# One layer's input projection: float32 groups replaced by split float32r passes, with the output gate in a sweep of its own

### What is the reference?

```python
# x (1024 tokens x 1024), ctx (256 x 1024): ten tiles of 128 tokens
mod_x = (silu(c) @ w_mod + b_mod); mod_c = (silu(c_ctx) @ w_mod + b_mod)
sh1, sc1, g1, sh2, sc2, g2 = split(mod_x, 6)        # csh1, csc1, ... from mod_c
hx = modulate(rms_norm(x, norm1_g), sh1, sc1)       # h * (1 + scale) + shift
hc = modulate(rms_norm(ctx, norm1_g), csh1, csc1)
px = split_cols(hx @ w_in, IN_SPLITS)               # w_in: 1024 x 2224
pc = split_cols(hc @ w_in, IN_SPLITS)
# IN_SPLITS: latent q 384, latent kv 256, rope key 32, mLSTM q 256, k 256, v 512, output gate 512, gates 16
# q, mLSTM q and the output gate are used for x alone; all is float32
```

### Which lines change?

The projection's first pass takes its keys, values and gates in float32r: weights and activations are each rounded to a high part (ScalarE) and a remainder (VectorE), and three passes are summed in PSUM, high by high, high by low and low by high. The products for the queries, the modulation and the latents stay float32. The output gate leaves the second pass and becomes a sweep of its own over the eight x tiles, between the passes, also in split float32r; its weights are loaded during the first pass, and the latents' weights after it. In the first pass the queries and the modulation move behind the keys and values. In the second, the latents of tile t + 1 are started before tile t is done, with the query latents in alternating banks. Rows of x are requested one tile ahead, in front of the modulation weights.

```diff
-                    sp.dma_start(m.wA[:, k, 256:1024], w_in_src[k][:, C_MQ + 256:C_O]).then_inc(m.s_wA[k], 16)
+                    sp.dma_start(m.wKV[:, k, :], w_in_src[k][:, C_MK:C_MK + 512]).then_inc(m.s_wA[k], 16)
+                    sp.dma_start(m.wVG[:, k, 0:256], w_in_src[k][:, C_MK + 512:C_O]).then_inc(m.s_wA[k], 16)
                     if k == KD // 2:
                         sp.dma_start(m.x1[:, :], csrc[1]).then_inc(m.s_x[1], 16)
                 w_all = a["w_in"].rearrange("l (k p) n -> p (l k) n", p=P)
-                sp.dma_start(m.wA[:, :, 1024:1040], w_all[:, :, C_G:]).then_inc(m.s_wA[KD], 16)
-                sp.dma_start(m.wA[:, :, 0:256], w_all[:, :, C_MQ:C_MQ + 256]).then_inc(m.s_wA[KD + 1], 16)
+                sp.dma_start(m.wVG[:, :, 256:272], w_all[:, :, C_G:]).then_inc(m.s_wA[KD], 16)
+                sp.dma_start(m.wMQ[:, :, :], w_all[:, :, C_MQ:C_MQ + 256]).then_inc(m.s_wA[KD + 1], 16)
 
             @block.gpsimd
...
+        wOh = m.at("w_ogate_hi", [P, KD, 512], F32R, m.wA_at)
+        wOl = m.at("w_ogate_lo", [P, KD, 512], F32R, m.W)
+        wKVh = m.at("w_kv_hi", [P, KD, 512], F32R, m.W + 16384)
+        wKVl = m.at("w_kv_lo", [P, KD, 512], F32R, m.wA_at)
+        wVGl = m.at("w_vg_lo", [P, KD, 272], F32R, m.wA_at + 16384)
+        wVGh = [m.at("w_vg_hi0", [P, KD // 2, 272], F32R, m.W + 32768), m.at("w_vg_hi1", [P, KD // 2, 272], F32R, o_lat + 16384)]
+        assert m.W + 32768 + 4352 <= m.wA_at and o_lat + 16384 + 4352 <= m.W
+        xh = [m.at(f"hx_hi{j}", [P, KD, P], F32R, SB0 + 4608 + 8192 + 4096 * j) for j in range(2)]
+        xl = m.at("hx_lo", [P, KD, P], F32R, m.R1 + 32768)
+        sxh = [m.at(f"sweep_hi{j}", [P, KD, P], F32R, m.wA_at + (25088 if j else 16384)) for j in range(2)]
+        sxl = [m.at(f"sweep_lo{j}", [P, KD, P], F32R, m.wA_at + (25088 if j else 16384) + 4096) for j in range(2)]
+        QB = (0, 2)
         hx = [m.at(f"hx{t}", [P, KD, P], F32, m.R1 + 4096 * t if t < 8 else m.R1 + 32768 + 4 * KEYS + 4096 * (t - 8)) for t in range(NT)]
         after_hx = m.R1 + 32768 + 4 * KEYS + 8192
...
 
-                pool.wait_ge(s_vg, NT)
...
+                sp.wait_ge(m.s_xn0, 1)
+                sp.dma_start(xt[TC % 2][:, :], xsrc[0]).then_inc(m.s_x[TC % 2], 16)
                 for t in range(TC, NT):
                     u, j = t - TC, t % 2
-                    sp.wait_ge(m.s_xn0, 1) if t == TC else sp.wait_ge(s_xn, t - 1)
-                    sp.dma_start(xt[j][:, :], xsrc[u]).then_inc(m.s_x[j], 16)
+                    if t + 1 < NT:
+                        sp.wait_ge(s_xn, t)
+                        sp.dma_start(xt[1 - j][:, :], xsrc[u + 1]).then_inc(m.s_x[1 - j], 16)
                     if u:
                         sp.wait_ge(s_mu, u)
                     sp.dma_start(wm[:, :, :], wm_src[:, :, u * 512 + M_G1:u * 512 + M_G1 + 512]).then_inc(s_wm, 16)
                     if u < KD // 2:
                         for k in range(2 * u, 2 * u + 2):
-                            sp.dma_start(m.wB[:, k, 0:C_MQ], w_in_src[k][:, 0:C_MQ]).then_inc(s_wB, 16)
-                            sp.dma_start(m.wB[:, k, C_MQ:], w_in_src[k][:, C_O:C_G]).then_inc(s_wB, 16)
+                            sp.dma_start(m.wO[:, k, :], w_in_src[k][:, C_O:C_G]).then_inc(s_wO, 16)
                     if u:
                         store(u - 1, 1 - j)
+                sp.wait_ge(s_vg, NT)
+                for k in range(KD):
+                    sp.dma_start(m.wL[:, k, :], w_in_src[k][:, 0:C_MQ]).then_inc(s_wB, 16)
                 store(TX - 1, 1)
                 for j in range(2):
...
+                def hx_hi(t):
+                    act.wait_ge(s_hxa, t + 1)
+                    act.wait_ge(s_hxd, t + 1)
+                    if t > 1:
+                        act.wait_ge(s_vg, t - 1)
+                    act.activation(xh[t % 2][:, :, :], hx[t][:, :, :], ACT.Copy).then_inc(s_xh, 1)
+
+                def sweep_hi(u):
+                    if u == 0:
+                        act.wait_ge(s_vg, NT)
+                    elif u == 1:
+                        act.wait_ge(s_mu, TX)
+                    else:
+                        act.wait_ge(s_o, u - 1)
+                    act.activation(sxh[u % 2][:, :, :], hx[u + TC][:, :, :], ACT.Copy).then_inc(s_sh, 1)
+
                 act.sem_inc(s_rstd, 1)
                 hx_copy(0)
+                hx_hi(0)
+                for k in range(KD):
+                    act.wait_ge(m.s_wA[k], 32)
+                    act.activation(wKVh[:, k, :], m.wKV[:, k, :], ACT.Copy).then_inc(s_wh, 1)
+                    act.activation(wVGh[k // 4][:, k % 4, 0:256], m.wVG[:, k, 0:256], ACT.Copy).then_inc(s_wh, 1)
+                    if k == 1:
+                        x_stats(1)
+                act.wait_ge(m.s_wA[KD], 16)
+                for e in range(2):
+                    act.activation(wVGh[e][:, :, 256:272], m.wVG[:, 4 * e:4 * e + 4, 256:272], ACT.Copy).then_inc(s_wh, 1)
                 for t in range(NT):
                     x = t >= TC
+                    if t and t + 1 < NT:
+                        x_stats(t + 1)
...
+                    else:
+                        act.wait_ge(s_kv, NT)
+                        act.wait_ge(s_wO, 16 * KD)
+                        for c in range(4):
+                            act.activation(wOh[:, 2 * c:2 * c + 2, :], m.wO[:, 2 * c:2 * c + 2, :], ACT.Copy).then_inc(s_oh, 1)
+                    act.wait_ge(s_vg, t + 1)
+                    act.activation(m.vaug[:, t, 2:4, 0:MV], PS[:, 3, 0:256].rearrange("p (h n) -> p h n", h=2), ACT.Copy)
+                    act.activation(m.g16[:, t, :], PS[:, 3, 256:272], ACT.Copy).then_inc(s_evg, 1)
+                    if t + 1 == NT:
+                        sweep_hi(0)
                     if x:
                         act.wait_ge(s_mu, t - TC + 1)
...
+
+                for u in range(TX):
+                    if u + 1 < TX:
+                        sweep_hi(u + 1)
+                    if u == 0:
+                        act.wait_ge(s_mr, TX)
+                    act.wait_ge(s_o, u + 1)
+                    act.activation(m.og[:, u, :], PS[:, u % 2, :], ACT.Copy).then_inc(s_eo, 1)
 
                 for t in range(NT):
...
+                def hx_lo(t):
+                    dve.wait_ge(s_xh, t + 1)
+                    if t:
+                        dve.wait_ge(s_vg, t)
+                    dve.tensor_tensor(xl[:, :, :], hx[t][:, :, :], xh[t % 2][:, :, :].bitcast(F32), ALU.subtract).then_inc(s_xl, 1)
+
+                def sweep_lo(u):
+                    dve.wait_ge(s_sh, u + 1)
+                    dve.tensor_tensor(sxl[u % 2][:, :, :], hx[u + TC][:, :, :], sxh[u % 2][:, :, :].bitcast(F32), ALU.subtract).then_inc(s_sl, 1)
+
                 dve.sem_inc(s_xn, 1)
                 hx_copy(0)
+                hx_lo(0)
+                for k in range(KD):
+                    dve.wait_ge(s_wh, 2 * k + 1)
+                    dve.tensor_tensor(wKVl[:, k, :], m.wKV[:, k, :], wKVh[:, k, :].bitcast(F32), ALU.subtract).then_inc(s_wl, 1)
+                    dve.wait_ge(s_wh, 2 * k + 2)
+                    dve.tensor_tensor(wVGl[:, k, 0:256], m.wVG[:, k, 0:256], wVGh[k // 4][:, k % 4, 0:256].bitcast(F32), ALU.subtract).then_inc(s_wl, 1)
+                    if k == 3:
+                        x_norm(1)
+                for e in range(2):
+                    dve.wait_ge(s_wh, 2 * KD + e + 1)
+                    dve.tensor_tensor(wVGl[:, 4 * e:4 * e + 4, 256:272], m.wVG[:, 4 * e:4 * e + 4, 256:272],
+                                      wVGh[e][:, :, 256:272].bitcast(F32), ALU.subtract).then_inc(s_wl, 1)
                 for t in range(NT):
                     u, j = t - TC, t % 2
+                    if t and t + 1 < NT:
+                        x_norm(t + 1)
                     if t + 1 < NT:
-                        x_norm(t + 1)
                         hx_copy(t + 1)
+                    dve.wait_ge(s_kv, t + 1)
+                    dve.tensor_copy(m.mk[:, t, :], PS[:, 2, 0:256])
+                    dve.tensor_copy(m.vaug[:, t, 0:2, 0:MV], PS[:, 2, 256:512].rearrange("p (h n) -> p h n", h=2)).then_inc(s_ekv, 1)
+                    if t + 1 < NT:
+                        hx_lo(t + 1)
+                    else:
+                        for c in range(4):
+                            dve.wait_ge(s_oh, c + 1)
+                            dve.tensor_tensor(wOl[:, 2 * c:2 * c + 2, :], m.wO[:, 2 * c:2 * c + 2, :], wOh[:, 2 * c:2 * c + 2, :].bitcast(F32),
+                                              ALU.subtract).then_inc(s_ol, 1)
+                        sweep_lo(0)
                     if u >= 0:
                         if u == 0:
                             dve.wait_ge(s_bm, 64)
...
+                def group(t, w, bank, lo, hi, signal):
+                    for k in range(KD):
+                        mm = pe.matmul(PS[:, bank, 0:hi - lo], hx[t][:, k, :], w[:, k, lo:hi], start=(k == 0), stop=(k == KD - 1))
+                    mm.then_inc(signal, 1)
+
```

(94 more changed lines are left out.)

### Where does the old version spend its time?

The page is one execution under the profiler, slowest core; times in us unless marked ns, Lnnn a source line. Parts: engine busy times, 40 slices in busy tenths (PEclk is TensorE's granted clock), DMA queues, the critical chain, the costliest instruction groups (busy, mean ns, idle before and its releaser), DMA issues.

```text
span 2524.3 us, 34308 instructions
## 1 busy us (share of the span) xinstructions
PE 2417.2 (96%) x11998; PEld 1641.0 (65%) x11998; DVE 1552.5 (62%) x1873; ACT 1052.3 (42%) x1340; POOL 520.5 (21%) x490
## 2 busy tenths in 40 slices
PE   6999998999997958999999999999999999999998
PEld 3775565455555845766766768777768668667775
DVE  1113437667765775877877867556545445449997
ACT  1221224354553214555655645324323323327774
POOL 0000023365667020211211211100110110101121
PEclk8999999999998978999999999999999999999999
DMA  7630013000012365978978879689888978979995
GB/s 293 217 126 1 27 52 114 4 8 3 4 53 72 125 235 183 321 251 301 319 245 309 318 243 332 229 328 372 304 295 326 312 249 328 311 248 386 382 387 199
DMA packets 239890, 556.13 MB, mean 220 GB/s; under 512 B 27585, under 2 KB 31074, under 8 KB 238690
## 3 DMA queue, kind: packets, MB, share of 16 engines
q1 hardware_dynamic: 224144, 508.44, 56.2%
q0 software_dynamic: 12832, 46.27, 6.9%
q10 hardware_dynamic: 2834, 0.36, 0.1%
HBM read 519.66 MB, written 35.36 MB: 220 GB/s over the span
## 4 chain that ended last, share of the span: by engine, by line
PE 57%; DMA 1%; DVE 1%; issue 1%; ACT 1%; POOL 0%; DVEq 0%; ACTq 0%; POOLq 0%
PE PS L2161 29%; PE PS L2175 14%; PE PS L2156 6%; PE PS L2170 3%; DMA acc_dram<-y,idxs 1%; PE PS L2121 1%; PE PS L2132 1%; PE PS L2146 1%; PE PS L2251 1%; ACT wh L2303 1%; DVE wl L2410 0%; PE PS L2142 0%; PE PS L2259 0%; PE PS L2262 0%; DVE hid L2428 0%
## 5 line engine op out<-in xcount | busy, mean ns | idle before, releaser
L2410 DVE TENSOR_TENSOR wl<-w,wh 128x2048 fp32r<-128x2048 f32 x312 | 713.5, 2289 | 237.5 <-ACT wh L2303 236.5
L2303 ACT ACTIVATE wh<-w 128x2048 fp32r<-128x2048 f32 x312 | 597.8, 1916 | 409.7 <-PE PS L2161 298.5
L2161 PE MATMUL PS<-wh,xTh 128*128 128x512 f32 x1088 | 352.8, 405 | 0.0
L2161 PE MATMUL PS<-wl,xTh 128*128 128x512 f32 x1088 | 336.4, 390 | 0.0
L2161 PE MATMUL PS<-wh,xTl 128*128 128x512 f32 x1088 | 335.6, 390 | 0.0
L2056 POOL COPY idxg<-tokens 128x1 int32 (+1 forms) x47 | 28.0, 614 | 1053.1 <-PE PS L2121 980.0
L2161 PEld LDWEIGHTS PS<-wh,xTh 128*128 128x128 f32 x1088 | 200.9, 189 | 62.9 <-issue 21.1
L2161 PEld LDWEIGHTS PS<-wl,xTh 128*128 128x128 f32 x1088 | 204.8, 188 | 43.8
L2161 PEld LDWEIGHTS PS<-wh,xTl 128*128 128x128 f32 x1088 | 204.6, 188 | 43.4
L2156 PE MATMUL PS<-w,xTr 128*64 128x512 f32 (+1 forms) x1088 | 181.0, 519 | 0.0
L2175 PE MATMUL PS<-wh,hTh 128*128 128x512 f32 x544 | 178.3, 409 | 1.5 <-DVE hTl L2403 1.5
(11 more groups left out here) (402 smaller groups left out, 3322.3 us busy)
## 6 DMA issues: line engine op xcount, KB each, us to landing
w<-in_w_gu_dram SPq DMA_DIRECT2D x544, 512.0 KB, 11.3
w<-in_w_down_dram SPq DMA_DIRECT2D x136, 1024.0 KB, 12.4
later_wmod<-in_w_mod_dram SPq DMA_DIRECT2D x8, 2048.0 KB, 8.1
wmod<-in_w_mod_dram SPq DMA_DIRECT2D x8, 1024.0 KB, 14.3
x<-in_x_dram SPq DMA_DIRECT2D x8, 512.0 KB, 3.8
rowm<-rowm_dram SPq DMA_DIRECT2D x16, 256.0 KB, 3.2
w_out<-in_w_out_dram SPq DMA_DIRECT2D x1, 4096.0 KB, 12.8
ox<-in_x_dram SPq DMA_DIRECT2D x8, 512.0 KB, 4.3
```

What stands on the lines that cost most here:

```text
L2161: mm = pe.matmul(PS[:, b[g], :], x[part.n][:, k, :], ws[s][:, kk, g, :], start=False, stop=end and x is xTl)
L2303: act.activation(wh[c % SLOTS][:, :], w[c][:, :], ACT.Copy).then_inc(s_hi, 1)
L2410: dve.tensor_tensor(wl[c % SLOTS][:, :], w[c][:, :], wh[c % SLOTS][:, :].bitcast(F32), ALU.subtract).then_inc(s_lo, 1)
```

### How long did it take before?

| | |
|---|---|
| time, median of 3 (lowest to highest) | 2532.01 us (2526.15 to 2547.8) |
| profiled execution | 2526.13 us, span 2524.3 us |
| TensorE busy | 2417.2 us, 96% of the span |
| VectorE, ScalarE busy | 1552.5 us (62%), 1052.3 us (42%) |
| 72 to 193 us, first pass, x tiles | TensorE busy 121.00 of 121.00, VectorE 20.45, ScalarE 27.46, granted clock 1.00, DMA share 0.49 |
| 197 to 362 us, second pass | TensorE busy 156.26 of 165.00, VectorE 62.30, ScalarE 38.57, granted clock 0.98, DMA share 0.04 |
| splitting 2048 columns of expert weights | ScalarE copy 1916 ns, VectorE subtraction 2289 ns |

### What was predicted before the run?

TensorE was taken to bound the projection, busy nearly without a gap. The terms 32 - 1.5 - 3 - 1 - 5 + 2 = 24 us led from 2532 to about 2508 us; predicted 2507 us, 2494 to 2526 in 8 of 10 cases.

### What happened to the run time?

Faster: a run takes 1.2% less time than it did.

The changed kernel takes 2504.9 us (median of four runs, 2502.49 to 2506.32) where the kernel before took 2531.23 us beside it (2526.15 to 2547.8). The ratio is 0.9884, with a 95% interval of 0.9838 to 0.9930. Run again later, it took 2508.11 us against 2531.37 us, ratio 0.9903 (0.9869 to 0.9938). In that repeat three of eight executions of the changed kernel (2516.82 to 2518.89 us) and three of eleven of the kernel before (2544.31 to 2549.93 us) ran at a mean granted clock of 0.970 or 0.971, the others at 0.977 to 0.980, and they are the longest of their kernel. The profiled execution's own span is 2502.1 us against 2524.3 us.

The account below looks back on a forecast made before the run.

Parts of the forecast that it names:

- Groups of 512 columns save 0.18 us a product, those of 272 columns 0.08 us, 32 us in all: First pass and output gate: three float32r passes replace each float32 product, saving 26 us plus 6 us, gross 32 us.
- The pass of 272 columns: Value-gate groups: one float32r pass estimated at 0.134 us, the streaming part scaled down, so 0.40 us for three.
- Tile 0 gains nothing: Start of the first pass: 1.5 us of gain lost to the wait for weights, and splitting adds about 3 us.
- the first term: Tile 0's first group already waits for its weights, 10.18 us for 16 matmuls, so its 1.5 us of gain is nothing.
- The second pass loses its cover: Without the output gate covering the latents' norm: hand-over costs 1 us, last tiles 5 us, one context-tile wait saves 2 us.
- The term of 5 us: Last two or three tiles of the second pass wait for column copies, exponentials and the last norm, about 5 us more.
- The strongest way to slower: Second pass follows the VectorE and ScalarE chain in all ten tiles, 4 us each, and TensorE's clock falls: 2540 us.
- Moving the requests for x gives nothing: Requests for rows of x: TensorE was not waiting for them, so moving them gains nothing.
- the term of nothing: The zero gain claimed for moving the requests for x, which TensorE did not wait for.

### Why was the prediction right, and where it was off?

The main cause of the outcome is the price of a product on TensorE, which was busy without a gap in the first pass before and after. A float32 product of 128x128 by 128x512 took 6.97 us / 8 = 0.871 us; three float32r passes in its place take 5.69 / 8 = 0.71 us, and 43.65 / 64 = 0.68 us in the output gate's sweep. Over the projection that freed 31.5 us; 26.8 us of it arrived at the projection's end, and the kernel went from 2531.23 to 2504.9 us. With the new order kept and all groups put back to float32 the kernel took 2525.3 us against 2529.7 us for the kernel before (ratio 0.9982, interval 0.9953 to 1.0012), and in the trace the projection ended 3.7 us early instead of 26.8. So the order by itself is worth a few microseconds at the projection's end (the interval of the times allows up to 12 us); it is what lets the cheaper products count. The Trainium skill, in "FP8 and Floating Point Precision", section "TensorE Precision Notes", says that true float32 takes four passes through the array; the trace agrees roughly, as one float32 product costs 0.871 / 0.233 = 3.7 of the measured float32r passes of 512 columns.

Point by point:

- *Groups of 512 columns save 0.18 us a product, those of 272 columns 0.08 us, 32 us in all.* Right. A tile's period fell from 17.06 to 15.13 us, ten times 1.93 us with tile 0's, and the output gate from 55.8 to 43.65 us: 19.3 + 12.2 = 31.5 us. The parts differ a little and make up for each other: 0.16 us a product for keys and values, 0.07 us for values and gates, 0.19 us in the sweep, and 0.08 us a tile in the transposes. The pass of 272 columns, estimated at 0.134 us, takes 0.126 us. With the output gate alone back in float32 the sweep took 55.2 us in place of 43.65 us and the projection ended 12.2 us later; the kernel's time, 0.9925 of the kernel before (0.9901 to 0.9950), is too coarse to confirm that size.
- *Tile 0 gains nothing, as its first group already waits for its weights, and pays 3 us for the splitting, 4.5 us in all.* The size is near, 3.6 + 1.9 = 5.5 us: tile 1 started 3.6 us later and the tile's gain of 1.9 us was not had. The reason for the first term failed. The 10.18 us of the first group were read as a wait for weights, but no idle time stands in it. The granted clock was 0.50 up to 40 us and 0.92 from 40 to 50 us, which is half speed until about 41.6 us and full speed after it. At that, eight products of 0.871 us begun at 35.51 us end at 45.5 us, by estimate, and the next work did start at 45.52 us. So the 3 us above the 6.97 us of later groups are the clock. The splitting cost about what was said: the first product started 3.84 us later and VectorE needed 0.94 us a chunk; with all key-value chunks split first it needed 0.62 us, and the next group started 1.75 us earlier.
- *The second pass loses its cover: 1 us at the hand-over, 5 us in the last tiles, less 2 us for a context tile.* The term of 5 us failed. TensorE waited 0.7 us at the hand-over and 1.5 us for the norm in x tiles, while the wait of 1.7 us for column copies went away, which the prediction had counted as growing. Without the output gate, the pass took 0.8 us less than before instead of 4 us more. What does this is the latents' group started a tile ahead: with it put back behind the tile's own work, the norm was waited for in all ten tiles, 18.7 us in place of 3.8 us, and the kernel took 2531.09 us against 2529.7 us, all of the gain gone. The strongest way to slower, a wait in every tile, was therefore a real one that this order avoids, though at 1.9 us a tile and not the 4 us that gave 2540 us, and it ended level with the kernel before and not slower.
- *Moving the requests for x gives nothing, as TensorE did not wait for them.* This step failed. It read a wait of the old order into the new one. A request could go out at the end of a tile's modulation products; from there to the transposes that need the rows it was 24 us in the old order (84.1 to 108.1 us; the request itself went out 13.8 us ahead), and it is 5.7 us in the new one (93.5 to 99.15 us), where these products stand at the end of the tile. With the requests put back to ask for each tile's rows one tile later, x was issued 3.6 us before TensorE was ready for it and landed 8.5 us after its issue, behind 2 MB of weights. TensorE waited 42.2 us in six tiles, the projection ended 54 us later, and the kernel took 2557.8 us, ratio 1.0114 (1.0077 to 1.0152). In the whole change x lands no faster, 8.3 us, but it is requested 18.6 us ahead. So the early request is worth some 54 us inside the change. In the kernel before TensorE does not wait for x in this pass; moving the request there alone was not tried. That the term of nothing did no harm to the sum is luck: the change already carries the early request, so the wait is absent both before and after.

The forecast of 24 us stood at 26.8 us in the trace: 31.5 - 5.5 + 0.8, where it had 32 - 4.5 - 4. Two sizes were off, the start 1 us too cheap and the second pass 5 us too dear.

### What carries over to other kernels?

Where TensorE runs without a gap, price a change of the pass from the starts of successive groups in the timeline, and not from busy time over count once two alternating groups overlap. When a group leaves a loop, ask what it covered and start the next tile's independent group in its place: here that kept 25 us. When products are reordered, go through every transfer again: one that nobody waited for can become the longest wait when the time from its request to its use shrinks, the more so behind a large one in the same queue. And before a long group is put down to a wait, look for idle time in it and at the granted clock.

### What did the runs show of the hardware?

- Idle time in front of TensorE cost more than its length. With x requested a tile later, six waits of up to 7.7 us went with a granted clock of 0.88 from 54 to 240 us (1.00 in the first pass without them), and the projection ended 54 us later for 42.2 us of waits. After the wait of 7.45 us that ended at 116.39 us, products of 272 columns started 0.23 us apart until 119.3 us and 0.13 us apart behind it.
- In tile 0 the granted clock stayed at 0.50, the 1.2 GHz level, longer when the splitting held TensorE up. From 40 to 50 us it averaged 0.92 before, 0.63 and 0.55 in two traces after, and 0.74 with the key-value chunks split first, so a part of the start's cost is the clock.
- The same float32r products of 512 columns started 0.233 us apart in the first pass (2.80 us / 12) and 0.227 us apart in the sweep (43.65 us / 192). No run here tells why.
- The expert stage, unchanged code, took between 1494.6 and 1506.0 us in eight traces; that range of 11.4 us is 0.5% of the kernel's time, so a smaller difference is better read at the stage itself.
